# Storing the result of a four-layer network piece by piece from its last stage

## What was changed

The block behind the last layer is gone. In the last layer's `stage_tail` SyncE waits for each part of `gate_parts` to be added into X and stores it (three times 512 KB, twice 256 KB), then waits for all five stores. The additions into X count up `S.res_next`, which stands at 4 * KT when the gate begins. In the first of the two layers the additions count up too, and nothing is stored.

```diff
@@ stage_tail, block.sync @@
                         sp.wait_ge(S.load2, 16)
                         if layer == 0:
                             sp.wait_ge(S.load, loads)
+                        else:
+                            for i, (_, ks) in enumerate(gate_parts):
+                                sp.wait_ge(S.res_next, 4 * KT + i + 1)
+                                sp.dma_start(d["out"][:, ks, :], X[:, ks, 0:L]).then_inc(S.store, 16)
+                            sp.wait_ge(S.store, 16 * len(gate_parts))
@@ stage_tail, block.vector, the loop over gate_parts @@
                             link(nc.vector.tensor_tensor(pg, pg, pp[:, ks, :], O.mult))
-                            nc.vector.tensor_tensor(X[:, ks, 0:L], X[:, ks, 0:L], pg, O.add)
+                            nc.vector.tensor_tensor(X[:, ks, 0:L], X[:, ks, 0:L], pg, O.add).then_inc(S.res_next, 1)
@@ the end of the program @@
         for layer in range(2):
             layer2(layer)
-        S, N = stage_sems()
-        with nc.Block() as block:
-            @block.sync
-            def _(sp):
-                sp.dma_start(d["out"], X[:, :, 0:L]).then_inc(S.store, 16)
-                sp.wait_ge(S.store, 16)
```

## The computation

```python
def second_block(x, p, ...):
    h = x
    for i in range(DEPTH):                       # 2 layers
        ...                                      # attention, gated MLP, w_o
        f = conv_ffn(rms_norm(h, pre_ffn_g[i]), w_up[i], conv_w[i], conv_b[i], w_down[i])
        h = h + rms_norm(f, post_ffn_g[i])
        gate = jax.nn.sigmoid(rms_norm(h, ple_norm_g[i]) @ w_ple_gate[i])
        h = h + gate * (p[i] @ w_ple_proj[i])
    return h
```

## Where the time went without the edit

| what | value |
|---|---|
| time, median of 3 runs | 2444.2 us (2442.47 to 2444.41) |
| profiled execution: its own time | 2442.42 us |
| profiled execution: its span | 2440.6 us |
| PE busy | 2269.5 us (93%) |
| DVE busy | 1473.6 us (60%) |
| ACT busy | 1089.1 us (45%) |
| SyncE's queue, share of the 16 engines' span | 23.1% |
| granted TensorE clock, mean | 0.975 |

### One profiled run, no edit

How to read it: one execution, slowest core, us unless ns; L and a number is a source line. 1 busy time by engine, 2 the same in 40 slices (tenths; PEclk the granted TensorE clock), 3 DMA queues, 4 the chain that set the end, 5 groups by cost and what they waited for, 6 DMA issues and landing times. The chain is left out here.

```text
span 2440.6 us, 36142 instructions
## 1 busy us (share of the span) xinstructions
PE 2269.5 (93%) x15278; PEld 1871.9 (77%) x15278; DVE 1473.6 (60%) x2260; ACT 1089.1 (45%) x1735; POOL 206.5 (8%) x104
## 2 busy tenths in 40 slices
PE   7999889789999987898899999999998899999998
PEld 5888667578888876686587888886786687888886
DVE  2133583739787796547667666347467577666356
ACT  3211472557557673336634334244246534334243
POOL 0000101523223240101000000000101000000000
PEclk8999999899999999999999999999999999999999
DMA  9111005211111112230122222231320022222321
GB/s 369 53 69 52 35 2 224 104 44 62 53 45 61 44 62 93 86 139 19 44 73 87 86 104 91 108 121 55 118 104 18 19 70 87 104 89 101 111 105 52
DMA packets 35201, 205.19 MB, mean 84 GB/s; under 512 B 3936, under 2 KB 5472, under 8 KB 14816
## 3 DMA queue, kind: packets, MB, share of 16 engines
q1 hardware_dynamic: 35040, 202.88, 23.1%
HBM read 200.77 MB, written 2.10 MB: 83 GB/s over the span
## 5 line engine op out<-in xcount | busy, mean ns | idle before, releaser
L300 PE MATMUL ps<-a_high,w_high 128*128 128x512 f32 (+1 forms) x1680 | 627.1, 373 | 34.0 <-DVE a_low L2610 18.5
L302 PE MATMUL ps<-a_high,w_low 128*128 128x512 f32 (+1 forms) x1680 | 619.5, 369 | 0.0
L301 PE MATMUL ps<-a_low,w_high 128*128 128x512 f32 (+1 forms) x1680 | 619.4, 369 | 0.0
L2228 DVE TENSOR_TENSOR w_low<-raw_ring,w_high 128x2048 fp32r<-128x2048 f32 x102 | 233.9, 2293 | 267.7 <-ACT w_high L2222 263.0
L300 PEld LDWEIGHTS ps<-a_high,w_high 128*128 128x128 f32 x1680 | 318.5, 190 | 97.4 <-DVE w_low L2228 26.2
L301 PEld LDWEIGHTS ps<-a_low,w_high 128*128 128x128 f32 x1680 | 318.8, 190 | 53.5 <-issue 1.4
L302 PEld LDWEIGHTS ps<-a_high,w_low 128*128 128x128 f32 x1680 | 318.4, 189 | 53.0
L2222 ACT ACTIVATE w_high<-raw_ring 128x2048 fp32r<-128x2048 f32 x102 | 195.2, 1914 | 358.8 <-PE ps L302 270.1
L300 PE MATMUL ps<-x_high,place_high 128*128 128x512 f32 (+1 forms) x704 | 251.0, 357 | 15.1 <-POOL place_low L292 7.8
L301 PE MATMUL ps<-x_low,place_high 128*128 128x512 f32 (+1 forms) x704 | 245.2, 348 | 0.0
L302 PE MATMUL ps<-x_high,place_low 128*128 128x512 f32 (+1 forms) x704 | 244.9, 348 | 0.0
(11 more groups left out here) (395 smaller groups left out, 3974.3 us busy)
## 6 DMA issues: line engine op xcount, KB each, us to landing
raw_ring<-w_dram SPq DMA_DIRECT2D x110, 1024.0 KB, 4.9
arena<-w_dram SPq DMA_DIRECT2D x26, 1024.0 KB, 7.6
place_raw<-wc_dram SPq DMA_DIRECT2D x48, 512.0 KB, 3.5
place_raw<-w_dram SPq DMA_DIRECT2D x11, 1024.0 KB, 4.9
ab_raw<-w_dram SPq DMA_DIRECT2D x10, 1024.0 KB, 4.9
x<-xT_dram SPq DMA_DIRECT2D x4, 512.0 KB, 13.9
out_dram<-x SPq DMA_DIRECT2D x1, 2048.0 KB, 7.2
arena<-r_dram SPq DMA_DIRECT2D x2, 992.0 KB, 5.9
```

The source lines that it names most:

```text
L300: nc.tensor.matmul(out, wh, xh, start=start, stop=False)
L301: nc.tensor.matmul(out, wh, xl, start=False, stop=False)
L302: return nc.tensor.matmul(out, wl, xh, start=False, stop=stop)
L2228: nc.vector.tensor_tensor(self.low(n), self.raw(n), self.high(n).bitcast(f32), O.subtract)\
```

## On the chip

The edit hardly moved the run time (-0.24%).

| what | before | after |
|---|---|---|
| time, median of 15 runs | 2444.01 us | 2439.19 us |
| ratio after to before, 95% interval | | 0.9976 (0.9966 to 0.9985) |
| profiled execution: its own time | 2442.42 us | 2429.57 us |
| profiled execution: its span | 2440.6 us | 2427.8 us |
| end of the last addition into x | 2432.75 us | 2425.36 us |

The change is worth 0.24%: 2444.01 * (1 - 0.9976) = 5.9 us by the ratio (3.7 to 8.3 by its interval) and 4.8 us by the two medians in the table. Among the 15 times of each kernel is one near 5690 us, which the ratio leaves out. The other 14 of the changed kernel lie between 2429.57 and 2444.37 us, and the profiled one is the lowest of them: its span is 12.8 us shorter than that of the kernel before, over twice what the change gives.

A forecast was written before the change was run, and what follows sets the result against it. TensorE, then a serial VectorE and ScalarE chain, bound the kernel up to the gate's last multiply, then the store alone. New landing 2432.75 + 0.1 + 2.5 = 2435.35 against 2440.2; 2444.2 - 4.85 = 2439.35, predicted 2439.3 us (2437.6 to 2441.2).

The forecast's parts named there:

- The store lies wholly on the path that sets the end: Behind the last addition into x only the 2 MB store works: issued at 2433.02 us, 7.2 us to land.
- Four pieces go early and nothing queues ahead of the last: During the gate's end: stores of tiles 4 and 5 land by 2429.6 us, tile 6 by 2431.5, before the last tile.
- The last 256 KB lands in 2.5 us: Last tile's store after the last addition: 2.8 us by the line through transfer sizes, taken as 2.5, where 2048 KB took 7.2.
- the loads' line: Landing time by transfer size: 1.4 us for each 512 KB and 2.1 us at no size, giving 7.7 us for 2048 KB.
- The block costs 0.27 us between the addition and the issue, and 0.1 would remain: Between last addition and store issue: block change takes 0.27 us; without it, issue follows within about 0.1 us.
- The sum: At the kernel's end: landing at 2435.35 us against 2440.2, so 4.85 us less and a time of 2439.35 us.
- The other side: Earlier stages, both layers: increments and shifted program cost some 7 us, time about 2446 us; chance 0.02 slower by over 0.2%.

## Looking back

### Why the prediction was right

The change made the kernel 0.24% faster (2444.01 to 2439.19 us, ratio 0.9976, interval 0.9966 to 0.9985), and the main cause is overlap: seven eighths of the result are now stored while the last parts of the gate are computed. Behind the last addition into x stands the landing of 256 KB in 2.0 us in place of that of 2048 KB in 7.2. From the end of that addition to the end of the span it was 7.85 us and is 2.44.

**The store lies wholly on the path that sets the end.** So the prediction said, and it held: with the store put back into one transfer, in the last stage and without the block, 7.67 us stood behind the last addition and the time was that of the kernel before (ratio 0.9994, 0.9984 to 1.0004).

**Four pieces go early and nothing queues ahead of the last.** It held: the fourth store landed 2.1 us before the fifth was issued (2423.24 and 2425.39), and the third at 2421.2, as the fourth was issued at 2421.24. With the four stored early and the last one from the old block, 2.71 us stood behind the addition (ratio 0.9981, 0.9971 to 0.999).

**The last 256 KB lands in 2.5 us.** This was the term that was mis-sized; it measured 2.0. The prediction laid a line through two sizes of weight loads (3.5 us for 512 KB, 4.9 for 1024 KB, hence 2.1 us at no size) and gave a store a discount of 0.3. Stores have a line of their own: 2.0, 2.8 and 7.2 us for 256, 512 and 2048 KB. From 512 to 2048 KB that is 4.4 us for 1536 KB, or 0.73 for each 256 KB, which leaves about 1.3 us at no size. With the last two tiles stored as one 512 KB transfer 3.14 us stood behind the addition, 0.70 more than with 256 KB. The one store before had already been 0.5 us under the loads' line at 2048 KB. Moving the whole line down by that would have given 2.3 us for 256 KB; the rest of the miss could be seen only from stores of other sizes. The Trainium skill, DMA: Bandwidth & Descriptors, section "Anatomy of one DMA — SWDGE (gpsimd) path", fits a transfer with about 2.0 us plus its bytes at 436 GB/s, for transfers issued by GpSimd; as an estimate that is 2.6 us for 256 KB and 6.8 us for 2048 KB. These stores, issued by SyncE, took 2.0 and 7.2: less at no size, more for each byte, and the measurement decides.

**The block costs 0.27 us between the addition and the issue, and 0.1 would remain.** It held: 0.03 us remained. Without the block but with one store, 0.18 us of the 7.85 were won; the block is not where the gain comes from.

**The sum.** 4.85 us were forecast; the end of the trace gives 7.85 - 2.44 = 5.41, the medians 4.8 and the ratio 5.9 (3.7 to 8.3). The miss of 0.5 us in the landing is smaller than what the times can tell, so the close agreement of the forecast 2439.3 with the measured 2439.19 is better than its terms, and in part luck.

**The other side.** The prediction's way to a slower kernel was that the increments and the shifted program disturb the earlier stages. It spoke of five increments; there are five in each of two layers. With the counting alone added to the kernel before, the ratio was 1.0001 (0.999 to 1.0011).

**What the profiled pair shows beyond the end.** Its spans differ by 12.8 us, and 7.39 of them lie ahead of the last addition. They are not the store's. Two steps of this lead lie in the last layer and were looked at. There the same instructions ran at a granted clock of 0.85 and 0.91 before and 1.00 after, and TensorE was busy 1.65 us longer before in each of the two. The other 4.05 us were not traced. The kernels of the four experiments have the lower clock there too: from 1980 to 2060 us its mean is 0.96 in the kernel before and in all four of them, and 1.00 over the same stretch of the changed kernel's profile (1976 to 2052.6 us). In kernels that have the same early part as the changed one the lead was gone: with the last two tiles stored together the last addition ended at 2434.76 us, with the last tile in a block of its own at 2434.79, both later than the 2432.75 of the kernel before and at its mean clock of 0.975. What stays open is why two of the changed kernel's 14 executions were granted 0.981 and 0.979 and took 2429.6 and 2429.9 us; no run here tells chance from anything else in them.

### What to carry to other kernels

A result that is stored whole behind the last instruction costs its whole landing (here 7.2 us of 2444); store each piece as it becomes final, keep the last one small, and price the change as the difference of two landings, taken from stores and not from loads. A block of its own around the store cost 0.2 to 0.3 us, so it is the pieces that matter. When the change is 5 us and single executions spread over 15, measure from a fixed instruction to the end of the span: the three profiles with one 2048 KB store gave 7.67 to 7.89 us there, and the three with pieces 2.44 to 3.14, while the spans of the six differ by up to 17.1.

### What the runs showed of the hardware

The granted clock differed between executions over the same instructions and the same waits. In the last layer the same 45 matmuls kept TensorE busy for 8.96 us at a mean clock of 0.85 in one trace and for 7.31 us at 1.00 in the other; 0.85 is a mixture of its two levels, 1.2 and 2.4 GHz. In the second place a matmul of 512 columns took 0.40 us ahead of the fall and 0.63 in it. The mean over an execution went with the time, loosely: 2429.57 us at 0.981 and 2444.37 us at 0.974 for the changed kernel, but also 2439.11 us at 0.971; and 2451.9 us at 0.967 for the kernel with only the counting added. The Trainium skill, TensorE: Matmul & The Clock Gate, section "Part 1: The HAM clock gate (the "warmup" mystery)", says that the clock is gated by how busy TensorE has been, and that the number of slow matmuls at the start of one kernel can differ from run to run. By that, idle parts are where such steps may come, and the trace agrees: TensorE had been idle 1.47 us shortly before the first fall and 2.76 us before the second. In the changed kernel the same waits of 1.47 and 2.75 us brought none.

The issue of a store on SyncE's queue took 0.34 to 0.40 us for 256 or 512 KB and 0.63 to 0.65 us for 2048 KB.
